# Mixture of experts on one core: token rows fetched and results added by indirect DMAs instead of selection matmuls

## The chip, the cores and the metric

The kernel runs on one core of a Trainium2 chip. The metric is the device time of one execution in microseconds (us), the median of several runs. PE is TensorE (PEld its weight loads), DVE is VectorE, ACT is ScalarE, POOL is GpSimd, SP is the engine whose queue issues most DMAs.

## The reference

A two-layer decoder trunk on 256 tokens of width 1024, in float32. Layer 0 mixes by gated linear attention and sliding-window attention and has a dense SwiGLU; layer 1 mixes by retention and sparse attention. The last step is the mixture of experts, and the change concerns it alone:

```python
def moe_swiglu(x, router_w, router_b, w_gate, w_up, w_down):
    logits = (x @ router_w).astype(jnp.float32) + router_b.astype(jnp.float32)
    top_val, top_idx = lax.top_k(logits, TOP_K)          # 2 of 8
    top_w = jax.nn.softmax(top_val, axis=-1)
    combine = jnp.sum(jax.nn.one_hot(top_idx, N_EXPERTS, dtype=jnp.float32) * top_w[..., None], axis=-2)
    out = jnp.zeros(x.shape, jnp.float32)
    for e in range(N_EXPERTS):
        out = out + combine[..., e:e + 1] * swiglu(x, w_gate[e], w_up[e], w_down[e])
    return out.astype(x.dtype)
```

Each expert has a hidden width of 3584. The result is added to the residual `h` and stored.

## The kernel before

Everything is written out by hand, engine by engine, with semaphores between the engines; nothing is scheduled by a planner. After layer 0, the mixer of layer 1 and the router, eight experts run one after the other (expert 0 apart, experts 1 to 6 in a hardware loop, expert 7 apart). An expert works only on the tokens that chose it: at most `CAP` = 96 slots at once. Experts with more tokens would be taken up again at the end (`MAX_MORE` further passes); in the profiled execution there are none.

**Products in three parts.** A float32 weight is split into an upper part `whi` (made by ACT, line 1388) and a remainder `wlo` (DVE, line 1977), and the activations likewise (`xehi`, `xelo`, `ehhi`, `ehlo`); a product is the three matmuls of lines 1043 to 1045. Weights arrive by DMA in slots of 2 MB, 21 for an expert, in a ring of 7 slots (SP, line 451). A slot has four quarters and `whi`, `wlo` four buffers, one for each quarter. So for each quarter: PE gives a buffer back, ACT splits, DVE makes the remainder, PE does six matmuls. SP loads a slot again once DVE has done its last quarter.

**One expert.** The hidden width is cut into seven slabs `j`. For each, PE does the gate slot, transposes the hidden rows of slab j-1 (`turn_hidden`, line 1059), does the up slot, and then the down slot of slab j-1. `ehrow` (DVE, line 2000) is silu(gate) times up. At the end it transposes slab 6, gathers the tokens of the next expert, and does the down slot of slab 6.

**Gather.** DVE makes a 0/1 matrix `pick` (line 1949: slot number equal to the token's rank in its expert) at slab 2 of the expert before. PE multiplies the rows `xn` of all tokens with it: 16 float32 matmuls of 96 columns (line 1023), which leaves the chosen tokens transposed in PSUM. DVE scales them into `xe` (line 1957), ACT makes `xehi` (1416), DVE `xelo` (1962), and the next expert can start.

**Scatter.** DVE makes `spreadw` (line 2006, the 0/1 matrix times the router's weight), PE transposes it (line 1090), DVE copies it out (line 2014). When expert i-1 is done, ACT copies its output to `osb` (line 1421). In slab 0 of expert i, behind the up slot, PE multiplies `osb` with `spreadwT` (line 1033, four matmuls of 512 columns), and DVE adds the two times 128 x 1024 results to `h` (line 1970). After expert 7 the same is done once more, and SP stores `h` (line 552) once DVE has signalled `moe_done` (line 2052).

Of the kernel before, what the change touches and what calls it, by code (L numbers as in the profile page):

```python
# [14 lines left out]
P = 128  # L15
# [62 lines left out]
CAP = 96  # L78
# [81 lines left out]
def build(nc, x, pos, consts, expert_consts, rowv, colv, w):  # L160
    with ExitStack() as ctx:
# [16 lines left out]
        con = sb("con", [P, NC])  # L178
        row = sb("row", [P, NR])
# [22 lines left out]
        mhalf = sb("mhalf", [P, 24])  # L202
        sm = sb("sm", [P, 512])
# [43 lines left out]
        spreadw = take("spreadw", [P, TT, CAP])  # L247
        spreadwT = take("spreadwT", [CAP, T])
# [4 lines left out]
        slots = take("slots", [NQ_MORE, MAX_MORE])  # L253

# [166 lines left out]
        moe_done = sem("moe_done")  # L421
        stored = sem("stored")
# [24 lines left out]
        def _(sp):  # L447
# [76 lines left out]

            def wait_split(i, r):

                sp.wait_ge(wlo_ready, i * 4 * MOE_SLOTS + 4 * (r + 1))
# [12 lines left out]
            sp.wait_ge(y_used, TT * N_EXPERTS)  # L540

            sp.wait_ge(list_ready, 1)
            with sp.If(any_item(sp) > 0):
                with sp.Fori(0, MAX_MORE) as k:
                    used, e, _ = item_of(sp, k)
                    i = k + N_EXPERTS
                    with sp.If(used > 0):
                        for r in range(MOE_SLOTS):
                            wait_split(i - 1 if r < RING else i, (r - RING) % MOE_SLOTS)
                            load_expert(e, r)  # L550
            sp.wait_ge(moe_done, 1)
            sp.dma_start(out.rearrange("(t p) n -> p t n", p=P), h[:, :, :]).then_inc(stored, 16)
            sp.wait_ge(stored, 16)
# [88 lines left out]
        def _(pe):  # L642
# [370 lines left out]
            mm(ps[1][:, 8:16], econ[:, D_ONE:D_ONE + P], chosen[:, 0, :], start=False, stop=True).then_inc(rank_done, 1)  # L1013
# [13 lines left out]
            def scatter(i):  # L1027

                pe.wait_ge(o_ready, 2 * i + 2)
                pe.wait_ge(spreadwT_ready, i + 1)  # L1030
# [6 lines left out]
            def expert(i, scatter_before, gather_next, more):  # L1037
                q0 = i * 4 * MOE_SLOTS

# [34 lines left out]
                for j in range(MOE_SLABS):  # L1074
# [3 lines left out]
                    if j == 1 and scatter_before:  # L1078
                        pe.wait_ge(y_used, i * 2)
# [3 lines left out]
                    if j == 0 and scatter_before:  # L1083
                        scatter(i - 1)
                    if j == 0 and more:
                        pe.wait_ge(y_used, i * 2)
                    if j == 3:
                        pe.wait_ge(spreadw_ready, i + 1)
# [3 lines left out]
                    if j == 1 and (scatter_before or more):  # L1092
# [4 lines left out]
                if gather_next:  # L1097
                    gather(i + 1, None)
# [3 lines left out]
            expert(0, False, True, False)  # L1102
# [14 lines left out]
            with pe.Fori(1, N_EXPERTS - 1) as i:  # L1117
                expert(i, True, True, False)
            expert(N_EXPERTS - 1, True, False, False)
            scatter(N_EXPERTS - 1)  # L1120
            with pe.If(any_item(pe) > 0):
                with pe.Fori(0, MAX_MORE) as k:
                    used, _, _ = item_of(pe, k)
                    with pe.If(used > 0):
                        i = k + N_EXPERTS
                        gather(i, i * 2)
                        expert(i, False, False, True)
                        scatter(i)
# [3 lines left out]
        def _(act):  # L1132
# [285 lines left out]
            def output(i):  # L1418
                act.wait_ge(quarter_used, (i + 1) * 4 * MOE_SLOTS)
                for half in range(2):  # L1420
# [6 lines left out]
            with act.Fori(1, N_EXPERTS - 1) as i:  # L1427
# [4 lines left out]
            with act.If(any_item(act) > 0):  # L1432
                with act.Fori(0, MAX_MORE) as k:
                    used, _, _ = item_of(act, k)
                    with act.If(used > 0):
# [3 lines left out]
                        output(i)  # L1439
# [3 lines left out]
        def _(dve):  # L1443
# [484 lines left out]
            for tt in range(TT):  # L1928
                for k, (src, dst) in enumerate(((chosen, comb), (rank, comb2))):
# [8 lines left out]
            link(V.scalar_tensor_tensor(rank[:, :, :], ps[1][:, 0:16].rearrange("p (t e) -> p t e", t=TT), 1.0, chosen[:, :, :],  # L1938
                                        ALU.add, ALU.mult))
            link(V.tensor_scalar(rank[:, :, :], rank[:, :, :], -1.0, None, ALU.add))  # L1940
# [4 lines left out]
            def make_pick(i, e, first, waits=True):  # L1945
                if waits:
                    dve.wait_ge(gather_done, i)
# [245 lines left out]
```

## Time and profile before

| what | value |
|---|---|
| runs (3) | 1589.99, 1595.11, 1595.14 us; median 1595.11 |
| profiled execution, first to last instruction | 1593.0 us |
| PE busy | 1518.2 us (95%) |
| PE weight loads busy | 1147.8 us (72%) |
| DVE busy | 1206.8 us (76%) |
| ACT busy | 1002.8 us (63%) |
| POOL busy | 29.9 us (2%) |
| DMA | 425.85 MB, mean 267 GB/s |
| shares of the chain that ended last | PE 92%, DVE 4%, ACT 1%, POOL 1% |

Instructions of one engine overlap in the trace (a matmul is shown with its whole passage through the array), so that the distance from start to start, not the duration, is what a matmul costs when PE is never idle. A number in brackets behind a timeline row is the idle time of the engine before it, and who ended it.

### The profile page before, as it was taken

The numbers are of one execution on the slowest core, as the hardware profiler recorded it, in microseconds if no ns is written. First come the engines' busy times: TensorE is split into PE (matmuls) and PEld (weight loads), VectorE is DVE, ScalarE is ACT, GpSimd is POOL, SyncE is SP. The second block draws the span as 40 slices with busy tenths as digits, with TensorE's granted clock in tenths as the row PEclk, the third lists the DMA queues.
The fourth block names the chain that finished last, engine by engine and source line by source line (L and its number), as shares of the span: only waits on it lengthen the run. The fifth ranks groups of instructions, "written<-read, shape, count | busy, mean of one in ns | idle before, by whom it ended". The sixth has DMA issues, their size and how long they took to land.

```text
span 1593.0 us, 20596 instructions
## 1 busy us (share of the span) xinstructions
PE 1518.2 (95%) x7519; PEld 1147.8 (72%) x7520; DVE 1206.8 (76%) x1356; ACT 1002.8 (63%) x1201; POOL 29.9 (2%) x25
## 2 busy tenths in 40 slices
PE   7978999999988899999999999999999999999996
PEld 5766999978866667767776776776776777777774
DVE  5555555455444579979989989989998998998995
ACT  5633444445223257858777777777777776776874
POOL 0110000001010000000000000000000000000000
PEclk9978999999956889999999999999999999999999
DMA  9272453356600369989999999998998998999960
GB/s 352 72 262 106 159 186 132 133 188 211 239 33 1 106 225 370 373 294 336 368 341 336 370 333 344 366 373 305 367 369 304 371 369 303 369 369 340 336 253 29
DMA packets 184285, 425.85 MB, mean 267 GB/s; under 512 B 5264, under 2 KB 13600, under 8 KB 184224
## 3 DMA queue, kind: packets, MB, share of 16 engines
q1 hardware_dynamic: 182464, 424.56, 72.9%
q8 instruction: 39, 0.64, 0.2%
q10 hardware_dynamic: 1760, 0.47, 0.1%
q14 instruction: 22, 0.18, 0.0%
HBM read 423.97 MB, written 1.05 MB: 267 GB/s over the span
## 4 chain that ended last, share of the span: by engine, by line
PE 92%; DVE 4%; issue 1%; ACT 1%; POOL 1%; DMA 0%; SPq 0%; DVEq 0%; ACTq 0%
PE ps L1043 20%; PE ps L1045 20%; PE ps L1044 20%; PE ps L801 3%; PE ps L799 3%; PE ps L800 3%; PE ps L731 2%; PE ps L675 2%; PE ps L1023 2%; PE ps L676 2%; PE ps L677 2%; PE ps L1033 2%; PE ps L783 1%; PE ps L785 1%; PE ps L784 1%
## 5 line engine op out<-in xcount | busy, mean ns | idle before, releaser
L1977 DVE TENSOR_TENSOR wlo<-ring,whi 128x1024 fp32r<-128x1024 f32 x672 | 813.2, 1223 | 84.7 <-ACT whi L1388 70.4
L1388 ACT ACTIVATE whi<-ring 128x1024 fp32r<-128x1024 f32 x672 | 713.6, 1065 | 217.4 <-PE ps L1045 217.4
L1043 PE MATMUL ps<-whi,xehi 128*96 128x512 f32 x896 | 360.0, 402 | 4.5 <-DVE xelo L1962 3.0
L1045 PE MATMUL ps<-wlo,xehi 128*96 128x512 f32 x896 | 355.1, 396 | 0.0
L1044 PE MATMUL ps<-whi,xelo 128*96 128x512 f32 x896 | 353.2, 394 | 0.0
L1043 PEld LDWEIGHTS ps<-whi,xehi 128*96 128x96 f32 x896 | 145.4, 162 | 65.0 <-DVE xelo L1962 3.1
L1045 PEld LDWEIGHTS ps<-wlo,xehi 128*96 128x96 f32 x896 | 145.2, 162 | 63.4
L1044 PEld LDWEIGHTS ps<-whi,xelo 128*96 128x96 f32 x896 | 145.9, 163 | 62.3 <-issue 1.9
L1043 PE MATMUL ps<-whi,ehhi 128*96 128x512 f32 x448 | 177.6, 396 | 2.5 <-DVE ehlo L1985 2.5
L1592 DVE TENSOR_TENSOR flo<-ring,fhi 128x1024 fp32r<-128x1024 f32 x82 | 100.1, 1224 | 102.4 <-ACT fhi L1224 102.4
L1045 PE MATMUL ps<-wlo,ehhi 128*96 128x512 f32 x448 | 175.9, 393 | 0.0
L1044 PE MATMUL ps<-whi,ehlo 128*96 128x512 f32 x448 | 175.4, 391 | 0.0
L1224 ACT ACTIVATE fhi<-ring 128x1024 fp32r<-128x1024 f32 x82 | 86.2, 1057 | 87.1 <-PE ps L801 35.2
L799 PE MATMUL ps<-xhi,fhi 128*128 128x256 f32 x352 | 99.1, 281 | 2.0 <-DVE xlo L1599 2.0
L801 PE MATMUL ps<-xhi,flo 128*128 128x256 f32 x352 | 99.4, 282 | 0.0
L800 PE MATMUL ps<-xlo,fhi 128*128 128x256 f32 x352 | 99.3, 282 | 0.0
L1043 PEld LDWEIGHTS ps<-whi,ehhi 128*96 128x96 f32 x448 | 72.2, 161 | 32.6 <-DVE ehlo L1985 2.7
L1045 PEld LDWEIGHTS ps<-wlo,ehhi 128*96 128x96 f32 x448 | 72.2, 161 | 31.6
L1044 PEld LDWEIGHTS ps<-whi,ehlo 128*96 128x96 f32 x448 | 72.4, 162 | 30.1
L1592 DVE TENSOR_TENSOR flo<-ring,pstage 128x1024 fp32r<-128x1024 f32 (+2 forms) x44 | 48.6, 1133 | 41.3 <-ACT pstage L1224 40.4
L675 PE MATMUL ps<-pstage,xhi 128*128 128x512 f32 (+2 forms) x176 | 68.6, 390 | 9.0 <-DVE flo L1592 6.9
L799 PEld LDWEIGHTS ps<-xhi,fhi 128*128 128x128 f32 x352 | 66.2, 188 | 2.6 <-DVE xlo L1599 2.4
(291 smaller groups left out, 1631.7 us busy)
## 6 DMA issues: line engine op xcount, KB each, us to landing
ring<-exp_w_gate_dram SPq DMA_DIRECT2D x56, 2048.0 KB, 7.7
ring<-exp_w_up_dram SPq DMA_DIRECT2D x56, 2048.0 KB, 7.7
ring<-exp_w_down_dram SPq DMA_DIRECT2D x56, 2048.0 KB, 8.0
ring<-ffn_w_gate_dram SPq DMA_DIRECT2D x5, 2048.0 KB, 8.8
ring<-ffn_w_up_dram SPq DMA_DIRECT2D x5, 2048.0 KB, 7.7
ring<-ffn_w_down_dram SPq DMA_DIRECT2D x5, 2048.0 KB, 7.8
ring<-w_in_o_dram SPq DMA_DIRECT2D x5, 2048.0 KB, 7.7
ring<-w_in_e_dram SPq DMA_DIRECT2D x3, 2048.0 KB, 18.1
```

Source lines behind the costliest of these rows:

```text
L675: mm(bank, a, w_hi[:, k, :], start=(q == k == 0), stop=False)
L676: mm(bank, a, w_lo[:, k, :], start=False, stop=False)
L799: mm(bank, whi_[:, k, :], xhi[:, k, :], start=(k == 0), stop=False)
L800: mm(bank, whi_[:, k, :], xlo[:, k, :], start=False, stop=False)
L801: last = mm(bank, wlo_[:, k, :], xhi[:, k, :], start=False, stop=(k == KC - 1))
L1043: mm(bank, hi, whi[:, q, cols], start=start, stop=False)
L1044: mm(bank, lo, whi[:, q, cols], start=False, stop=False)
L1045: return mm(bank, hi, wlo[:, q, cols], start=False, stop=stop)
L1224: A(upper(n), quarter(n, False), ACT.Copy).then_inc(upper_ready, 1)
L1388: A(whi[:, q, :], ring[:, place(n), q * 1024:(q + 1) * 1024], ACT.Copy).then_inc(whi_ready, 1)
L1592: V.tensor_tensor(quarter(n, True), quarter(n, False), upper(n), ALU.subtract).then_inc(lower_ready, 1)
L1977: V.tensor_tensor(wlo[:, q, :], ring[:, place(MOE + r), q * 1024:(q + 1) * 1024], whi[:, q, :].bitcast(F32), ALU.subtract).then_inc(wlo_re ...
```

## The change

`CAP` becomes 128, so an expert always works on 128 slots. Slots without a token of their own are filled with tokens that did not choose this expert, with weight 0, so that the 128 row numbers are all different. The rank of the tokens is formed so that this comes out.

**Gather.** The normalised rows `xn` are stored once to a DRAM tensor `xn_rows` (SP, before the loads of the rest of expert 0). At slab 3 PE multiplies `pick` with a two-column matrix `tok_w` (token number, weight of this expert), which gives for each slot its row number and weight (`index`). DVE copies them to `next_at` and `next_w`. POOL issues an indirect DMA that fetches the 128 rows into `xrows`. At the end of the expert, PE transposes them (`turn_rows`, eight transposes) where it had the gather matmuls. Expert 0 is still gathered by matmuls.

**Scatter.** `h` is stored to `out` before the experts. ACT scales the output of the expert by `slot_w` while it copies it to `osb`. POOL issues an indirect DMA from `osb` to the rows `slot_at` of `out` that adds to what stands there. `spreadw`, its transposes, the scatter matmuls and DVE's additions are left for the further passes alone. Before DVE overwrites `slot_w` and `slot_at` (slab 2), and before ACT overwrites `osb`, they wait for the DMA before (`scattered`). At the end SP waits for the eighth one, and stores nothing more.

```diff
-CAP = 96
+CAP = 128
...
+            sp.wait_ge(xn_ready, 4)
+            sp.dma_start(xn_rows.rearrange("(t p) n -> p t n", p=P), xn[:, :, :]).then_inc(xn_stored, 16)
+            sp.wait_ge(h_ready, 8)
+            sp.dma_start(out.rearrange("(t p) n -> p t n", p=P), h[:, :, :]).then_inc(base_stored, 16)
...
+            def index(i):
+
+                pe.wait_ge(pick_ready, i + 1)
+                for tt in range(TT):
+                    last = mm(ps[6][0:CAP, 0:2], pick[:, tt, :], tok_w[:, tt, :], start=(tt == 0), stop=(tt == 1))
+                last.then_inc(index_done, 1)
+
+            def turn_rows(i):
+
+                pe.wait_ge(rows_in, 16 * i)
+                for c in range(KC):
+                    last = nc.tensor.transpose(ps[4 + c // 4][:, c % 4 * CAP:(c % 4 + 1) * CAP],
+                                               xrows[:, c * P:(c + 1) * P], ident[0:CAP, 0:CAP])
+                last.then_inc(gather_done, 1)
...
-                    if j == 0 and scatter_before:
-                        scatter(i - 1)
...
+                    if j == 3 and gather_next:
+                        index(i + 1)
...
                 if gather_next:
-                    gather(i + 1, None)
+                    turn_rows(i + 1)
                 down(MOE_SLABS - 1)
...
             def output(i):
                 act.wait_ge(quarter_used, (i + 1) * 4 * MOE_SLOTS)
+                act.wait_ge(slot_ready, i + 1)
+                if not (isinstance(i, int) and i == 0):
+                    act.wait_ge(scattered, i * 16)
+                for half in range(2):
+                    A(osb[:, half * 512:(half + 1) * 512], ps[2 + half][0:CAP, :], ACT.Copy,
+                      scale=slot_w[:, 0:1]).then_inc(o_ready, 1)
...
+            def next_index(i):
+
+                dve.wait_ge(index_done, i + 1)
+                V.tensor_copy(next_w[:, :], ps[6][0:CAP, 1:2]).then_inc(index_ready, 1)
+                V.tensor_copy(next_at[:, :], ps[6][0:CAP, 0:1]).then_inc(index_ready, 1)
+
+            def this_index(i):
+
+                dve.wait_ge(index_ready, 2 * i + 2)
+                if not (isinstance(i, int) and i == 0):
+                    dve.wait_ge(scattered, 16 * i)
+                V.tensor_copy(slot_w[:, :], next_w[:, :]).then_inc(slot_ready, 1)
+                V.tensor_copy(slot_at[:, :], next_at[:, :]).then_inc(slot_at_ready, 1)
...
-                        if j == 0 and scatter_before:
-                            add_output(i - 1)
...
+                        if j == 2 and k is None:
+                            this_index(i)
                         if j == 2 and gather_next:
                             make_pick(i + 1, e + 1, first)
+                        if j == 3 and gather_next:
+                            next_index(i + 1)
...
+            def gather_rows(i):
+
+                pool.wait_ge(index_ready, 2 * i + 2)
+                nc.gpsimd.indirect_dma_start(out=xrows[:, :], out_offset=None, in_=xn_rows,
+                                             in_offset=bass.IndirectOffsetOnAxis(ap=next_at[:, 0:1], axis=0)
+                                             ).then_inc(rows_in, 16)
+
+            def scatter_add(i):
+
+                pool.wait_ge(o_ready, 2 * i + 2)
+                pool.wait_ge(slot_at_ready, i + 1)
+                nc.gpsimd.indirect_dma_start(out=out, out_offset=bass.IndirectOffsetOnAxis(ap=slot_at[:, 0:1], axis=0),
+                                             in_=osb[:, :], in_offset=None, compute_op=ALU.add
+                                             ).then_inc(scattered, 16)
```

PE at the end of an expert in the loop, before: the last matmuls of the down slot of slab 5, the transposes of slab 6 (`ehrow`), the gather, and the first matmuls of the down slot of slab 6.

```order
L1044 MATMUL ps<-whi,ehlo 96x512
L1045 MATMUL ps<-wlo,ehhi 96x512
L1057 REGISTER_ALU
L1059 MATMUL ps<-con,ehrow 128x96 x4
L1017 REGISTER_ALU
L1023 MATMUL ps<-pick,xn 128x96 x16
L1067 REGISTER_ALU
L1043 MATMUL ps<-whi,ehhi 96x512
```

The same place of PE now (lines of the changed kernel; `xrows` are the fetched rows).

```order
L1091 MATMUL ps<-whi,ehlo 128x512
L1092 MATMUL ps<-wlo,ehhi 128x512
L1104 REGISTER_ALU
L1106 MATMUL ps<-con,ehrow 128x128 x4
L1067 REGISTER_ALU
L1069 MATMUL ps<-con,xrows 128x128 x8
L1114 REGISTER_ALU
L1090 MATMUL ps<-whi,ehhi 128x512
```

Eight transposes stand where sixteen selection matmuls stood, and the outputs are 128 columns or rows wide.

PE behind the up slot of slab 0, before: the scatter of the expert before stands between the up slot of slab 0 and the gate slot of slab 1. Now the matmuls on both sides of it follow each other.

```order
L1043 MATMUL ps<-whi,xehi 96x512
L1044 MATMUL ps<-whi,xelo 96x512
L1045 MATMUL ps<-wlo,xehi 96x512
L1033 MATMUL ps<-osb,spreadwT 128x512 x4
L1043 MATMUL ps<-whi,xehi 96x512
L1044 MATMUL ps<-whi,xelo 96x512
```

DVE at slab 2 of an expert in the loop, before: between two stretches of `wlo`, it makes `ehrow` and `pick`.

```order
L1977 TENSOR_TENSOR wlo<-ring,whi 128x1024
L1996 REGISTER_ALU
L2000 TENSOR_TENSOR ehrow<-egate,ps 96x512
L1947 REGISTER_ALU
L1949 ISA
L1949 TENSOR_SCALAR pick<-con,rank 128x96
L1949 ISA
L1949 TENSOR_SCALAR pick<-con,rank 128x96
```

DVE at the same place now; the register instructions ahead of `ehrow` are as before.

```order
L2079 TENSOR_TENSOR ehrow<-egate,ps 128x512
L2025 ISA
L2027 REGISTER_ALU
L2028 COPY slot_w<-next_w 128x1
L2029 COPY slot_at<-next_at 128x1
L2010 REGISTER_ALU
L2011 ISA
L2011 COPY tok_w<-sm 128x2
L2014 ISA
L2014 TENSOR_SCALAR pick<-con,rank 128x128
L2014 ISA
L2014 TENSOR_SCALAR pick<-con,rank 128x128
```

Three small copies came in between `ehrow` and `pick`, the first two behind the wait for the accumulating DMA of the expert before.

## Rows read from the trace of the kernel before

**Rows 1.** The page: granted PE clock in 40 slices, tenths of full speed.
```profile
PEclk9978999999956889999999999999999999999999
```

**Rows 2.** One expert in the loop: busy time of engines, clock, DMA share, GB/s.
```profile
core 0: us, PE busy (x) PEld busy (x) DVE busy (x) ACT busy (x) POOL busy (x), PEclk, DMA share, GB/s
1071.82:1198.01 126.19, 126.19 (x576) 88.77 (x575) 114.22 (x111) 96.13 (x102) 0.00 (x0) 1.00 0.95 349
```

**Rows 3.** Line 1962, whose eight instructions precede the eight experts.
```profile
L1962 DVE TENSOR_TENSOR xelo<-xe,xehi x8: 958/959/960, 565.6 to 1450.4; 128x768 fp32r<-128x768 f32 x8
```

**Rows 4.** Groups by shape: a matmul of layer 0 whose weights are 128 wide.
```profile
L784 PE MATMUL ps<-flo,hhi 128*128 128x512 f32 x88 | 34.6, 393 | 0.0
```

**Rows 5.** Timeline of PE around the scatter (start us, us, engine line op).
```profile
1086.35 3.60 PE L1033 MATMUL ps<-osb,spreadwT 96*128 96x512 f32 x8
...
1090.02 0.39 PE L1044 MATMUL ps<-whi,xelo 128*96 128x512 f32 x1
```

**Rows 6.** Timeline of the end of expert 6, all engines.
```profile
1444.34 0.49 PE L1059 MATMUL ps<-con,ehrow 96*128 96x96 f32 x4
...
1444.67 3.74 PE L1023 MATMUL ps<-pick,xn 128*128 128x96 f32 x32
...
1446.77 0.55 DVE L1985 TENSOR_TENSOR ehlo<-ps,ehhi 128x384 fp32r<-128x384 f32 x1
...
1448.19 0.45 PE L1043 MATMUL ps<-whi,ehhi 128*96 128x512 f32 x1
1448.44 1.02 DVE L1957 TENSOR_TENSOR xe<-ps,col 128x384 f32<-128x384 f32 x2 [1.12 <-PE ps L1023]
...
1450.38 0.96 DVE L1962 TENSOR_TENSOR xelo<-xe,xehi 128x768 fp32r<-128x768 f32 x1 [0.91 <-ACT xehi L1416]
...
1453.79 0.39 PE L1043 MATMUL ps<-whi,xehi 128*96 128x512 f32 x1
```

**Rows 7.** Timeline of the end of expert 7 and of the kernel.
```profile
1570.53 0.49 PE L1059 MATMUL ps<-con,ehrow 96*128 96x96 f32 x4
...
1572.96 0.55 DVE L1985 TENSOR_TENSOR ehlo<-ps,ehhi 128x384 fp32r<-128x384 f32 x1
1573.56 0.48 PE L1043 MATMUL ps<-whi,ehhi 128*96 128x512 f32 x1 [2.54 <-DVE ehlo L1985]
...
1579.39 1.08 ACT L1421 ACTIVATE osb<-ps 96x512 f32<-96x512 f32 x2 [7.23 <-PE ps L1045]
...
1588.19 0.06 DVE L2052 MEMSET slots<- 16x5 f32 x1 [2.64 <-issue]
1588.29 0.40 SPq L552 DMA_DIRECT2D out_dram<-h  x1
```

**Rows 8.** Timeline of the start of expert 0.
```profile
556.41 0.57 PE L1013 MATMUL ps<-chosen,con 128*128 128x8 f32 x2
...
557.23 0.17 DVE L1940 TENSOR_SCALAR rank<-rank 128x16 f32<-128x16 f32 x1
```

**Rows 9.** Timeline at slab 2: DVE's first quarter behind `pick`, and its use by PE.
```profile
1121.63 3.49 DVE L1977 TENSOR_TENSOR wlo<-ring,whi 128x1024 fp32r<-128x1024 f32 x3
...
1123.77 0.39 PE L1043 MATMUL ps<-whi,xehi 128*96 128x512 f32 x1
```

**Rows 10.** DMA in one expert: GB/s in 40 slices; a weight load's KB and us to landing.
```profile
GB/s 391 14 221 412 364 388 394 219 83 407 315 408 358 403 347 365 361 370 400 339 410 307 401 342 395 345 341 377 368 406 375 397 305 399 373 376 391 304 406 379
...
ring<-exp_w_gate_dram SPq DMA_DIRECT2D x7, 2048.0 KB, 7.7
```

**Rows 11.** Timeline of layer 0: POOL and DVE at the same time.
```profile
71.72 3.91 POOL L2064 TENSOR_TENSOR sm<-sm,mhalf 128x20 f32<-128x20 f32 x1 [0.24 <-DVE sm L1489]
...
73.31 0.33 DVE L1497 TENSOR_TENSOR xn<-pr,trig 128x160 f32<-128x160 f32 x1
73.55 0.32 DVE L1498 TENSOR_TENSOR xn<-pr,trig 128x160 f32<-128x160 f32 x1
```

**Rows 12.** Loads of `x` in two halves of 0.5 MB: time to landing.
```profile
DMA to landing us min/median/max: 3.8/4.2/4.6
```

More of the change, by code:

```diff
@@ L178, in build @@
         con = sb("con", [P, NC])
+        row_at = here()
         row = sb("row", [P, NR])
@@ L1035, in scatter, with expert @@
                     last.then_inc(scatter_done, 1)
-            def expert(i, scatter_before, gather_next, more):
+            def expert(i, gather_next, k=None):
                 q0 = i * 4 * MOE_SLOTS
+                first = isinstance(i, int) and i == 0
                 def product(bank, hi, lo, q, n, start, stop):
@@ L1091, in expert @@
                         last.then_inc(spreadwT_done, 1)
-                    if j == 1 and (scatter_before or more):
+                    if j == 1 and not first:
                         pe.wait_ge(o_ready, i * 2)
@@ L1117, in _ @@
             with pe.Fori(1, N_EXPERTS - 1) as i:
[L1118 to L1120 removed]
+                expert(i, True)
+            expert(N_EXPERTS - 1, False)
             with pe.If(any_item(pe) > 0):
@@ L1125, in _ @@
                         i = k + N_EXPERTS
-                        gather(i, i * 2)
-                        expert(i, False, False, True)
-                        scatter(i)
+                        gather(i, k * 2 + 2)
+                        expert(i, False, k)
+                        scatter(i, k)
         @block.scalar
@@ L1426, in _ @@
             expert(0, False, True, True)
-            with act.Fori(1, N_EXPERTS - 1) as i:
+            expert(1, True, True, False)
+            with act.Fori(2, N_EXPERTS - 1) as i:
                 expert(i, True, True, False)
@@ L2049, in _ @@
                         next_tokens(i)
-                        expert(i, e, first, False, False)
-                        add_output(i)
-            V.memset(slots[:, :], 0.0).then_inc(moe_done, 1)
+                        expert(i, e, first, False, k)
+                        add_output(k)
+                V.memset(active[:, :], 0.0).then_inc(more_done, 1)
+            V.memset(cmx[:, :, :], 0.0).then_inc(moe_done, 1)
         @block.gpsimd
@@ L2097, in _ @@
             rsqrts(rstd[:, 6:8])
+            def gather_rows(i):
[9 more added lines that the diff above has]
+                                             ).then_inc(scattered, 16)
+            pool.wait_ge(xn_stored, 16)
+            pool.wait_ge(router_done, 1)
+            gather_rows(1)
+            pool.wait_ge(base_stored, 16)
+            scatter_add(0)
+            for i in range(1, N_EXPERTS):
+                if i + 1 < N_EXPERTS:
+                    pool.wait_ge(gather_done, i + 1)
+                    gather_rows(i + 1)
+                pool.wait_ge(scattered, 16 * i)
+                scatter_add(i)
 _WEIGHTS = ["w_in_e", "gla_gate_up", "w_out_e", "ffn_w_gate", "ffn_w_up", "ffn_w_down", "w_in_o",
```

107 lines of the change are left out of this document (72 added, 35 removed).

## The prediction, made before the changed kernel was run

> **What bounds the kernel now.** I went first to the busy times of each engine in one expert [rows 2]. The first instruction of line 1962 stands at 565.6 us and the last at 1450.4 [rows 3]: the experts take some 1,000 of the 1593 us. In one of them, 126.19 us long, PE is busy for all 126.19, DVE for 114.22 (91%), ACT for 96.13. DMA moves 349 GB/s with a busy share of 0.95, so it could be a second bound; its slices of some 3 us reach 404 to 412 and fall to 14 and 83 [rows 10], so the transfers run at about 405 GB/s and pause when the ring is full. Every weight load lands 7.7 us after its issue [rows 10], while the ring is seven slots of 126.19 / 21 = 6.01 us deep; a load is issued 42 us before DVE wants it and is there 34 us early. PE is the bound, and what is worth something is what takes PE out of its row of matmuls.
>
> The timeline shows two such places in each expert besides the hidden transposes. **The scatter** begins at 1086.35, and the second matmul behind it at 1090.02 [rows 5]. From 1448.19 to 1453.79 PE does 24 matmuls in 5.60 us, 0.233 each [rows 6]; so the scatter holds PE for 1090.02 - 1086.35 - 0.23 = 3.44 us. **The end of an expert**: the hidden transposes start at 1444.34, the gather at 1444.67, the down slot at 1448.19, that is 3.85 us from the transposes to the down slot [rows 6]. Expert 7 has no gather, and shows what lies under it: transposes at 1570.53, down slot at 1573.56, 3.03 us, with PE idle for 2.54 and released by `ehlo` [rows 7]. The chain there is the last quarter of PE, ACT's `whi`, DVE's `wlo`, then `ehlo`. The gather is for the greater part cover over a wait.
>
> **The change, term by term (us of the span).**
>
> Scatter, experts 1 to 7: 7 x -3.44 = **-24.1**. ACT's `osb` and its place stay. DVE loses the four additions behind it.
>
> End of experts 0 to 6. The eight transposes: four of 96 columns go from 1444.34 to 1444.67, 0.082 each [rows 6]; by width a 128-wide one is 0.110. So transposes of both kinds are over after 12 x 0.11 = 1.3 us, and PE then waits for `ehlo`. That is 128 columns wider; 384 columns took 0.55 us [rows 6], 512 at the same rate 0.13 more. So 3.03 + 0.13 = 3.16 instead of 3.85, 7 x -0.69 = **-4.8**. Whoever took the whole gather for removed would book 7 x (3.52 - 0.88) = -18.5 here. For expert 7, +0.13.
>
> Does the wait move on to the start of the next expert? With the rows turned at 1445.7, DVE can go on to `xe` as soon as `ehlo` is done, at 1447.45. `xe`, `xehi`, `xelo` took 1448.44 to 1451.34, 2.90 us [rows 6]; a third wider they take at most 3.87, so `xelo` is there at 1451.3, as before. The next `wlo` takes 3.49 / 3 = 1.16 to 1.23 us and is ready at 1452.5; PE wants it at 1453.79 - 0.69 = 1453.1. Margin 0.6, cost nothing; without it the excess times seven.
>
> Wider hidden transposes, 24 an expert outside that wait: 24 x 0.028 = 0.67, eight experts **+5.4**. `spreadw`'s two transposes leave: 8 x 2 x 0.11 = **-1.8**. `index` comes in seven times in the stream: two float32 products, as four passes, each priced by a 128-wide transpose (0.11), and a little for the change of kind: 0.55, between 0.2 and 1.0, **+3.9** (1.4 to 7).
>
> The main matmuls keep 512 columns but get 128-wide weights instead of 96. In layer 0 a matmul with 128-wide weights lasts 393 ns [rows 4], with 96-wide ones 0.39 us (the last of [rows 6]): **0**. If the 3 ns that rounding leaves were real, the 4032 of them (8 experts, 21 slots, 24 each) would give +12; I take nothing, since no row shows a difference.
>
> DVE at slab 2: three copies and a wait for the third come in ahead of `pick`. Such small operations cost 0.2 each at the router (0.17 and the step to the next [rows 8]); I take 0.6 for all. DVE's first quarter behind `pick` is ready at 1121.63 + 1.23 = 1122.86, PE wants it at 1123.77 [rows 9]: margin 0.91. Cost **0**; at the upper bound of four times 0.2 plus a wider `pick` of 0.15 it is still in the margin. The waits for `scattered` stand there and at `osb`, some 45 us or more behind the issue of that DMA; a weight load lands in 7.7. Cost 0.
>
> Start of expert 0: two more small products (0.57 for such a one [rows 8]), four or five more small operations of DVE in a chain at 0.2, and `xe`, `xehi`, `xelo` a third wider (up to +0.97): 0.9 + 0.8 + 0.8 = **+2.5** (1 to 4). The two stores of 1 MB ahead of the loads run while DMA has little to do.
>
> The end of the kernel. `osb` is complete at 1579.39 + 1.08 = 1580.47, and the span ends at 1593.0: 12.5 us for scatter, additions, DVE's branch (2.64 idle ahead of 1588.19) and the store (4.7 from 1588.29) [rows 7]. Now it is one indirect DMA. No row shows one. Its lower bound is a plain transfer of the same 0.5 MB, 4.2 us [rows 12]; the upper one twice the 4.7 of the store, since it reads and writes, plus 2 for POOL: 11.4. I take 7, nearer to the plain transfer with a start by software: 7 - 12.5 = **-5.5** (-8.3 to -1.1).
>
> The Trainium skill ("DMA: Bandwidth & Descriptors", Anatomy of one DMA) gives such a DMA about 2.0 us plus its bytes over 436 GB/s; by that estimate 3.2 us, and the sum would be 3.8 lower. No row here shows it.
>
> Sum: -24.1 - 4.8 + 0.1 + 5.4 - 1.8 + 3.9 + 2.5 - 5.5 = **-24.3**. The span of 1593.0 becomes 1568.7. The median of the runs is 2.1 above the span, which gives 1570.8; I write **1571**. With the bounds above (-6.8 and +9.0 us in sum) its own range is 1563 to 1580.
>
> **The rivals.**
>
> A. The indirect DMAs hold up DVE. POOL makes the descriptors of 15 transfers while DVE is at work on `wlo`, which reads two operands from SBUF, 91% of the time. If POOL's instruction shuts DVE out for its whole length d, PE loses d less the margin, about 1.2 (0.6 behind the start of an expert, 0.9 at slab 2). With d = 4 it is 15 x 2.8 = +42, and the kernel takes 1613; it decides from d = 2.8 on. For it: POOL is slow, 3.91 us for twenty powers. Against it: within that very instruction, DVE's operations with two operands from SBUF start at 73.31 and 73.55, 0.24 apart for 160 elements, undisturbed [rows 11]. Chance 0.10.
>
> The rule is that of the Trainium skill ("SBUF — State Buffer", Who interferes with whom): a VectorE instruction with two SBUF inputs contends with a GpSimd one that reads SBUF, and the one that comes later is blocked. By that rule, the trace disagrees in the one place where the two meet, though POOL may have read its few elements by then.
>
> B. PE waits at more places. The scatter and gather gave DVE and ACT time to catch up; without them the margins of 0.6 and 0.9 are gone if the small operations cost twice what I took. Two us an expert come back: -24 + 14 = -10, 1585. Against it: slabs 1 to 6 have no scatter, and PE doesn't wait in them [rows 2]. Chance 0.12.
>
> C. The end and what surrounds the program gain nothing: the accumulating DMA takes 12 us or more, or its queue costs time before the first instruction. 1577 to 1583. Chance 0.13.
>
> D. DMA becomes the bound. Two transfers of 0.5 MB in each expert make 45.1 MB; at 405 GB/s that is 111 us of the new 123, and only if an accumulating transfer takes the engines 16 us more (12 us of room and 34 us of lead over eight experts) would PE wait for weights, 1600 or more. Chance 0.04.
>
> E. No change, from parts of B and C together: 1587 to 1600, chance 0.04. A lower clock from PE's new waits belongs here: a wait of 2.54 us in expert 7 left the clock at full [rows 1, 7].
>
> **How the numbers follow.** Forecast 0.57, A 0.10, B 0.12, C 0.13, D 0.04, E 0.04. A measurement of this kernel tells 0.5%, 8 us, from no change. Faster by over 8 (below 1587): the forecast, B, C: 0.82. Within: E and the milder part of A: 0.08. Slower: the rest, 0.10. The range takes in B and C: 1562 to 1589; A and D lie above it.
>
> **What would show it.** In the trace of the changed kernel: an expert in the loop is 123.1 us long (126.19 - 3.44 - 0.69 + 0.67 - 0.22 + 0.55). PE has one idle time in it, about 1.9 us, ahead of the down slot of slab 6, ended by `ehlo`. The matmul with `whi` stays at 0.233 from start to start. DMA's share stays at or below 1. From the end of `osb` to the end of the span about 7 us. Wrong would be: idle time of PE ended by `wlo` at slabs 0 to 3, `wlo` longer than 1.23 while POOL's DMA runs, or ACT waiting for weights.

## The result and the profile after

| kernel | runs | median us | lowest to highest |
|---|---|---|---|
| before | 5 | 1595.11 | 1589.99 to 1597.55 |
| after | 5 | 1551.43 | 1549.17 to 1562.24 |

The ratio is 0.9736 (95% interval 0.9706 to 0.9766): 2.6% faster. The forecast was 1571 with a range from 1562 to 1589; the result lies 20 us below it, outside the range. The profiled execution of after is the slowest of its five (1562.24, span 1560.4), for the most part because of the granted clock ahead of the experts (below); so the stages are compared, not the ends.

First the granted clock, the eight instructions of `xelo`, which answer to [rows 1] and [rows 3], and one expert in the loop, which answers to [rows 2] (the columns are the same).

```profile
PEclk9988999999965769999999999999999999999999
```

```profile
L2041 DVE TENSOR_TENSOR xelo<-xe,xehi x8: 1225/1226/1227, 574.4 to 1427.0; 128x1024 fp32r<-128x1024 f32 x8
```

```profile
1064.04:1185.03 120.99, 119.20 (x546) 98.79 (x545) 112.44 (x108) 97.36 (x102) 2.81 (x2) 1.00 1.00 367
```

An expert takes 120.99 us instead of 126.19, 2.1 less than the 123.1 forecast. PE is no longer busy throughout: 1.8 us are idle. DVE fell by 1.8, DMA's share rose from 0.95 to 1.00. From the first `xelo` to the end of the span it is 986.0 us, before 1027.4: the change is worth 41.4 there. Ahead of the first `xelo`, 574.4 stands against 565.6. In this stretch the clock was at 1.2 GHz for 133.3 us in sum, against 123.2 in the profile of before (added up from the clock's records, up to the first `xelo`); over all profiles of this study, in which the kernels are nearly alike there, the first `xelo` stands between 556 and 574 and this sum between 96 and 133. Two kernels with the same instructions in the experts as after (one has them in another order) show how much that is: order_hhl and shift256 (below) have their first `xelo` at 563.4 and 574.3, and take 985.8 us from there to the end, both.

The end of an expert, all engines, which answers to [rows 6]:

```profile
1058.59 0.60 PE L1106 MATMUL ps<-con,ehrow 128*128 128x128 f32 x4
...
1059.02 1.04 PE L1069 MATMUL ps<-con,xrows 128*128 128x128 f32 x8
1059.76 0.58 ACT L1438 ACTIVATE ehhi<-ps 128x512 fp32r<-128x512 f32 x1
1061.03 0.69 DVE L2064 TENSOR_TENSOR ehlo<-ps,ehhi 128x512 fp32r<-128x512 f32 x1
...
1061.63 1.28 DVE L2036 TENSOR_TENSOR xe<-ps,col 128x512 f32<-128x512 f32 x2
...
1061.85 0.49 PE L1090 MATMUL ps<-whi,ehhi 128*128 128x512 f32 x1 [1.79 <-DVE ehlo L2064]
```

From the transposes to the down slot 1061.85 - 1058.59 = 3.26 us (before 3.85), with 1.79 of idle time ended by `ehlo`. This is the wait forecast at 3.16 and 1.9.

The stretch that was not forecast. PE does the up slot of slab 1, the down slot of slab 0 and the gate slot of slab 2, 72 main matmuls with nothing between them. Here are the first and the last of them (start, duration), of after and then of before at the same point of its program:

```profile
1084.10 0.47 PE L1090 MATMUL ps<-whi,xehi 128*128 128x512 f32 x1
...
1100.30 0.40 PE L1092 MATMUL ps<-wlo,xehi 128*128 128x512 f32 x1
```

```profile
1095.63 0.45 PE L1043 MATMUL ps<-whi,xehi 128*96 128x512 f32 x1
...
1112.11 0.39 PE L1045 MATMUL ps<-wlo,xehi 128*96 128x512 f32 x1
```

The last one lasts 0.40 and 0.39 us, which tells nothing. The distance from the first start to the last is 16.20 us after and 16.48 before, 0.28 less over 71 steps. The mean of all direct steps (start of a main matmul to the start of the next, experts 2 to 6) is 0.2271 us against 0.2314: 4.3 ns. The durations moved as well, by less than the 0.01 us of a timeline; the page has their means in ns (before, then after):

```profile
L1045 PE MATMUL ps<-wlo,xehi 128*96 128x512 f32 x896 | 355.1, 396 | 0.0
```

```profile
L1092 PE MATMUL ps<-wlo,xehi 128*128 128x512 f32 x896 | 351.5, 392 | 0.0
```

The end of the kernel, which answers to [rows 7]:

```profile
1550.99 1.26 ACT L1467 ACTIVATE osb<-ps,slot_w 128x512 f32<-128x512 f32 x2 [7.21 <-PE ps L1092]
1553.01 1.57 POOL L2194 DMA_INDIRECT out_dram<-osb,slot_at  x1 [117.84 <-ACT osb L1467]
```

`osb` is complete at 1552.25 and the span ends at 1560.4: 8.2 us, forecast 7, before 12.5. The two kinds of indirect DMA, the accumulating one first (duration on POOL, then us from issue to landing):

```profile
L2194 POOL DMA_INDIRECT out_dram<-osb,slot_at x8: 1566/1600/2502, 702.7 to 1553.0; - x8
...
DMA to landing us min/median/max: 6.1/10.3/10.7
```

```profile
L2186 POOL DMA_INDIRECT xrows<-xn_rows_dram,next_at x7: 1218/1222/1311, 638.5 to 1369.3; - x7
...
DMA to landing us min/median/max: 7.3/7.9/8.6
```

### The profile page after: what moved, and what is told of

It is laid out like the page before. It is cut to its first block, busy times and chain, and to the rows that moved or that the text cites. A ratio compares the mean times of both kernels' runs of the same rounds, so it can differ in the third digit from the quotient of the medians.

```text
span 1560.4 us, 20093 instructions
## 1 busy us (share of the span) xinstructions
PE 1472.5 (94%) x7307; PEld 1238.2 (79%) x7308; DVE 1194.3 (77%) x1344; ACT 1012.2 (65%) x1201; POOL 52.3 (3%) x41
## 4 chain that ended last, share of the span: by engine, by line
PE 90%; DVE 5%; ACT 2%; issue 1%; POOL 1%; DMA 0%; POOLq 0%; SPq 0%; DVEq 0%; ACTq 0%
PE ps L1090 20%; PE ps L1092 20%; PE ps L1091 20%; PE ps L828 3%; PE ps L829 3%; PE ps L830 3%; PE ps L760 2%; PE ps L704 2%; PE ps L705 2%; PE ps L706 2%; PE ps L1106 1%; PE ps L812 1%; PE ps L813 1%; PE ps L814 1%; PE ps L792 1%
## 5 line engine op out<-in xcount | busy, mean ns | idle before, releaser
L2056 DVE TENSOR_TENSOR wlo<-ring,whi 128x1024 fp32r<-128x1024 f32 x672 | 812.3, 1224 | 65.5 <-ACT whi L1431 16.5
L1090 PE MATMUL ps<-whi,xehi 128*128 128x512 f32 x896 | 355.7, 397 | 4.9 <-DVE xelo L2041 3.4
L1092 PE MATMUL ps<-wlo,xehi 128*128 128x512 f32 x896 | 351.5, 392 | 0.0
L1091 PE MATMUL ps<-whi,xelo 128*128 128x512 f32 x896 | 350.7, 391 | 0.0
L1090 PEld LDWEIGHTS ps<-whi,xehi 128*128 128x128 f32 x896 | 169.5, 189 | 38.9 <-DVE xelo L2041 3.5
L1092 PEld LDWEIGHTS ps<-wlo,xehi 128*128 128x128 f32 x896 | 169.1, 189 | 35.9
L1091 PEld LDWEIGHTS ps<-whi,xelo 128*128 128x128 f32 x896 | 169.6, 189 | 33.8
L1090 PE MATMUL ps<-whi,ehhi 128*128 128x512 f32 x448 | 176.2, 393 | 15.0 <-DVE ehlo L2064 15.0
L1092 PE MATMUL ps<-wlo,ehhi 128*128 128x512 f32 x448 | 174.7, 390 | 0.0
L1091 PE MATMUL ps<-whi,ehlo 128*128 128x512 f32 x448 | 174.6, 390 | 0.0
L1090 PEld LDWEIGHTS ps<-whi,ehhi 128*128 128x128 f32 x448 | 84.2, 188 | 33.9 <-DVE wlo L2056 12.1
```

Of the source, the lines that this page charges most:

```text
L1090: mm(bank, hi, whi[:, q, cols], start=start, stop=False)
L1091: mm(bank, lo, whi[:, q, cols], start=False, stop=False)
L1092: return mm(bank, hi, wlo[:, q, cols], start=False, stop=stop)
L2056: V.tensor_tensor(wlo[:, q, :], ring[:, place(MOE + r), q * 1024:(q + 1) * 1024], whi[:, q, :].bitcast(F32), ALU.subtract).then_inc(wlo_re ...
```

## The experiments

All times are medians; "72 matmuls" is the distance of the two rows shown above, taken at the same point of each program, "expert" is from one `xelo` to the next in the middle of the loop, and "rest" is from the first `xelo` to the end of the span, so without the stretch in which the clock varies. Ratios are against runs of before made beside each kernel (medians 1593.58 to 1599.91). "Place" is where the stationary rows (`xehi`, `xelo`, `ehhi`, `ehlo`) start relative to the moving rows (`whi`, `wlo`), in bytes modulo 256, worked out from the allocation.

| kernel | columns, distance of stationary rows | place | 72 matmuls | expert | rest |
|---|---|---|---|---|---|
| before | 96, 384 B | 0 and 128 in turn | 16.48 | 126.19 | 1027.4 |
| cap128 | 128, 512 B | 0 | 16.21 | 124.86 | 1016.3 |
| pad128 | 96, 512 B | 0 | 16.39 | 125.54 | 1022.2 |
| after | 128, 512 B | 0 | 16.20 | 120.99 | 986.0 |
| dma96 | 96, 384 B | 0 and 128 in turn | 16.47 | 122.2 | 999.1 |
| dma112 | 112, 448 B | 0, 192, 128, 64 | 16.51 | 122.8 | 1002.8 |
| scatter_only | 128, 512 B | 0 | 16.21 | 121.63 | 991.7 |
| order_hhl | 128, 512 B | 0 | 16.20 | 120.99 | 985.8 |
| stride136 | 128, 544 B | steps of 32 | 16.58 | 123.5 | 1009.9 |
| shift128 | 128, 512 B | 128 | 16.65 | 123.7 | 1006.4 |
| shift256 | 128, 512 B | 0 (256 off) | 16.21 | 120.99 | 985.8 |
| shift_both | 128, 512 B | 0 | 16.23 | 121.05 | 988.2 |

### Which part of the change brings what

**dma96**: the changed kernel with 96 slots.

```diff
-CAP = 128
+CAP = 96
```

> The changed kernel with 96 slots. If width or address count: step 0.231, and against the kernel before only what the DMAs save: scatter 7 x 3.44, end of an expert 7 x 0.8, the end of the kernel 5, less index 2 and start 2: about 1563. If the indirect DMAs as such made the step shorter, it is 0.227 here and the time about 1545.

Measured: 1570.08 us (4 runs, 1562.66 to 1574.27), ratio 0.9836 (0.9780 to 0.9893). This is 7 above what was expected for this kernel. In its profile the clock fell to 1.2 GHz for 3.41 us at PE's wait for `ehlo` in two experts of the loop, which take 123.7 instead of 122.2 for it, and once more in expert 7; the profile of after has no such fall at this wait (1.8 us long there, 1.97 here). An undisturbed expert is 4.0 shorter than before. The terms of the prediction without its wider tiles (-3.44 for the scatter, -0.82 at the end of an expert, about -0.2 for `spreadw`'s transposes, +0.55 for `index`) give 3.9. That the time is so near to the forecast of 1571 is luck: that one has 5.4 us for wider transposes in it, which this kernel doesn't do.

**cap128**: the kernel before with 128 slots and its matmuls left as they were.

```diff
-CAP = 96
+CAP = 128
```

> The kernel before with 128 slots for each expert instead of 96, and nothing else (selection matmuls, no indirect DMA; spreadw and spreadwT moved to the room of the row constants). In the changed kernel the three matmuls of a product started every 0.227 us, before every 0.231, over 4032 of them 17.5 us. If the width of the expert's tiles, or the place in SBUF that comes with it, makes the difference, the step is 0.227 here too: 17 us less for that, some 7 more for wider transposes and for the start, about 1585. If it is the absence of other work on PE or of DVE's additions, the step stays at 0.231 and the time is 1600.

Measured: 1579.55 (7 runs, 1577.46 to 1586.67), ratio 0.9915 (0.9884 to 0.9945). A third more rows in every gather, transpose and product make the kernel 15 us faster, with the expert at 124.86. In the profiles, from the first `xelo` on, it is 11.1 (1016.3 against 1027.4); the rest lies ahead of the experts, where the clock varies. Nothing of the DMAs is in it, and the step is 0.2272, in after 0.2271: the gain comes from the main matmuls, by the 128 columns or by the place of the rows that comes with them. Over 4032 matmuls it is 17 us, of which the wider transposes and gathers take back some 6.

**scatter_only**: the changed kernel with the gather of experts 1 to 7 by matmuls again.

```diff
-                    turn_rows(i + 1)
+                    gather(i + 1, None)
```

> The changed kernel, but the tokens of experts 1 to 7 are gathered by the matmuls with pick again (no rows fetched); only the results go by the accumulating DMA. If the gather was cover over the wait for ehlo: PE's idle time at the end of an expert is gone, the gather takes its 3.5 us, and an expert is 0.6 us longer than in the changed kernel, the whole 4 us (1555). If the gather's time was to be had in full: 2.6 us an expert, 18 in all (1570).

Measured: 1562.51 (4 runs, 1556.96 to 1565.69), ratio 0.9790 (0.9738 to 0.9843), expert 121.63. PE at the end of an expert, and the expert:

```profile
1055.44 0.60 PE L1106 MATMUL ps<-con,ehrow 128*128 128x128 f32 x4
1055.88 3.74 PE L1054 MATMUL ps<-pick,xn 128*128 128x128 f32 x32
```

```profile
1062.07:1183.70 121.63, 121.63 (x570) 101.40 (x569) 112.45 (x109) 97.19 (x102) 1.54 (x1) 1.00 0.99 364
```

PE is busy for the whole 121.63, and the sixteen gather matmuls of two passes each are there (3.74 us); without them the expert is 0.64 shorter. (The 0.64 was expected, the time of 1555 wasn't; from the first `xelo` on it is 5.7 more than after, 991.7.) The gather was for the greater part cover over the wait for `ehlo`, as the prediction had it.

### What shortens the main matmuls

**pad128**: before, with 96 slots, but the tiles' rows 512 bytes apart.

```diff
-        xehi = take("xehi", [P, KC, CAP], F32R)
+        xehi = take("xehi", [P, KC, 128], F32R)[:, :, 0:CAP]
```

(and `xelo`, `ehhi`, `ehlo` likewise)

> The kernel before with 96 slots, but the tiles xehi, xelo, ehhi, ehlo are laid out for 128 and the first 96 columns used, so that they start at the addresses of the changed kernel. If the addresses count, the step is 0.227 and the time 1595 - 17 = 1578. If the width of the weights counts, the step is 0.231 and the time 1595.

Measured: 1594.56 (10 runs, 1586.54 to 1597.86), ratio 0.9989 (0.9966 to 1.0011), so no difference in time that the runs can tell; 72 matmuls 16.39 and a step of 0.2300, about a third of the way from 0.2314 to 0.2271 and neither of the two that were expected. With 96 columns, rows 512 bytes apart at equal place bring 1.4 ns of the 4.3.

**stride136** and **dma112**: the changed kernel with rows 136 elements apart, and with 112 slots.

```diff
-        xehi = take("xehi", [P, KC, CAP], F32R)
+        xehi = take("xehi", [P, KC, 136], F32R)[:, :, 0:CAP]
```

```diff
-CAP = 128
+CAP = 112
```

> The changed kernel (128 slots), but the rows of the tiles xehi, xelo, ehhi, ehlo are 136 elements apart, so that the 128-wide weights no longer start 512 bytes apart. If the width alone counts, the step stays at 0.227 us; if the addresses count as well, it goes back to 0.231 and an expert is 2.1 us longer (123.1).

> The changed kernel with 112 slots. Matmuls with 96-wide weights started every 0.2314 us, with 128-wide ones every 0.2271. If the step falls with the width, it is about 0.229 here; if only full width has the short step, 0.231; if all beyond 96 have it, 0.227. Hidden transposes stand between 0.082 and 0.109 each.

Measured: 1575.03 and 1572.54 (one run each), 72 matmuls 16.58 and 16.51. All 128 columns with rows 544 bytes apart lose the whole gain: the width alone isn't it either. The change needed both.

**order_hhl**: the three products of after in the order that layer 0 has.

```diff
-                    mm(bank, lo, whi[:, q, cols], start=False, stop=False)
-                    return mm(bank, hi, wlo[:, q, cols], start=False, stop=stop)
+                    mm(bank, hi, wlo[:, q, cols], start=False, stop=False)
+                    return mm(bank, lo, whi[:, q, cols], start=False, stop=stop)
```

> The changed kernel, but the three matmuls of a product in the order of layer 0: upper with upper, then the same weights with the remainder, then the lower weights. Layer 0 has 128-wide weights too and a step of 0.231 in the kernel before and in the changed one. If the order (same weights twice running) makes that, the step is 0.231 here and an expert 123.1 us; if not, 0.227 and 121.0.

Measured: 1551.01 (one run), 16.20. The order doesn't matter in the experts. Layer 0 has 128-wide weights too, and its steps are 0.231 in after as in before, so something else had to differ there.

**shift128**, **shift256**, **shift_both**: after, with an unused tile that moves the stationary tiles by 128 or 256 bytes against the moving ones, or both together by 128.

```diff
+        take("gap", [P, 32])
         xehi = take("xehi", [P, KC, CAP], F32R)
```

```diff
+        take("gap", [P, 64])
         xehi = take("xehi", [P, KC, CAP], F32R)
```

```diff
+        take("gap", [P, 32])
         whi = take("whi", [P, 4, 1024], F32R)
```

> The changed kernel with 32 unused elements (128 bytes of each partition) ahead of the four expert tiles xehi, xelo, ehhi, ehlo. Their rows still start 512 bytes apart and a weight load still takes a whole row of 128 columns, but they no longer start at the same place within 512 bytes as the moving weight tiles whi and wlo. If the short step between main matmuls comes from whole 512-byte rows alone, the mean step stays 0.227 us and an expert 121.0 us. If it wants weights and moving operand at the same place within 512 bytes, the step is 0.231 us and an expert 123.1 us (504 products of 4.3 ns more), the time about 1567 to 1572 us.

> The changed kernel with a gap of 64 elements (256 bytes) between the moving tiles and the stationary tiles. If only equal places within 512 bytes give the short step, it is 0.231 to 0.233 us, an expert 123.1 to 123.8 us. If equal places within 256 bytes are enough, the step is 0.227 us.

> The changed kernel with the gap of 32 elements (128 bytes) ahead of whi instead of ahead of xehi: the weight tiles and the moving tiles of the experts move together and stand at the same place within 512 bytes, at another one than in the changed kernel. If their place relative to each other decides, the step is 0.227 us and an expert 121.0 us. If a certain absolute place decides, it is 0.231 to 0.233 us and an expert 123.1 to 123.8 us, as in shift128.

Measured (one run each): 1578.64, 1562.06, 1557.28 us. No instruction differs from after. PE over the 72 matmuls of shift128, and its expert:

```profile
1089.66 0.48 PE L1091 MATMUL ps<-whi,xehi 128*128 128x512 f32 x1
...
1106.31 0.40 PE L1093 MATMUL ps<-wlo,xehi 128*128 128x512 f32 x1
```

```profile
1069.08:1192.90 123.82, 122.03 (x546) 98.91 (x545) 112.68 (x109) 97.39 (x102) 2.82 (x2) 1.00 0.99 364
```

16.65 us instead of 16.20, and the expert 2.7 to 2.8 longer: 128 bytes of address take back the whole gain of the wider tiles (2.2 an expert) and somewhat more. That the time is 27 above after is only in part this; from the first `xelo` on it is 20.4. The expert of shift256 at the same point:

```profile
1063.96:1184.95 120.99, 119.20 (x546) 98.73 (x545) 112.42 (x109) 97.33 (x102) 2.81 (x2) 1.00 1.00 373
```

Equal to after. So with 128 columns the place relative to each other decides between the short step and a longer one: 0 and 256 bytes apart it is short, 128 apart it isn't. Moving both kinds by 128 bytes changes next to nothing (shift_both, 0.2273). shift256 and shift_both take 11 and 6 us more than after; with an expert of the same length, that lies for the most part ahead of the first `xelo`.

### The best version

**early**: after, with the last hidden transposes and `turn_rows` one quarter sooner, ahead of the last quarter of slab 5's down slot, so that `ehlo` is made under it. Slab 6 gets tiles of its own, `ehhi2` and `ehlo2`, in the room of `h`; ACT and DVE do them ahead of the last two quarters.

```diff
+                        if early and j == MOE_SLABS - 2 and f == 3:
+                            turn_hidden(MOE_SLABS - 1)
+                            if gather_next:
+                                turn_rows(i + 1)
...
-                turn_hidden(MOE_SLABS - 1)
-                if gather_next:
-                    turn_rows(i + 1)
+                if not early:
+                    turn_hidden(MOE_SLABS - 1)
```

> The changed kernel; at the end of an expert PE transposes slab 6 and the fetched rows one quarter earlier, ahead of the last quarter of the down slot of slab 5, with a second pair of ehhi and ehlo in the room of h, and ACT and DVE make them ahead of the last two quarters of the down slot of slab 6. If the idle time ahead of that slot (2.06 us in the changed kernel, 2.85 in expert 7) is latency of ehlo, it goes: 119.2 us an expert, 7 x 1.8 + 2.6 = 15 us less than the changed kernel, some 1537. If DVE is at its limit there and the wait only moves to the start of the next expert, an expert stays at 120.5 or more and the gain is under 5.

> The kernel of the run early once more, for a comparison with early_aligned on one chip and for a longer series: about 1538 us, an expert in the loop 119.1 us, a step of 0.227 us in the experts and 0.231 us in layer 0.

Measured: 1537.99 (4 runs, 1534.74 to 1543.10), ratio 0.9654 (0.9624 to 0.9684); once more as early2: 1535.93 (6 runs, 1534.37 to 1541.14), ratio 0.9642 (0.9613 to 0.9670). PE and the expert in early2:

```profile
1165.16 0.60 PE L1110 MATMUL ps<-con,ehrow 128*128 128x128 f32 x4
1165.59 1.04 PE L1072 MATMUL ps<-con,xrows 128*128 128x128 f32 x8
1166.38 0.48 PE L1094 MATMUL ps<-whi,ehhi 128*128 128x512 f32 x1
```

```profile
1051.39:1170.50 119.11, 119.11 (x546) 98.68 (x545) 112.15 (x110) 97.19 (x102) 2.82 (x2) 1.00 1.02 379
```

The wait is gone, and with it 1.88 us an expert. DMA's share of 1.02 costs nothing yet: PE is busy throughout.

**early_aligned**, **early_phase**, **all_phase**: early with the tiles of layer 0 and layer 1 at multiples of 512 bytes; with only `ehhi2` and `ehlo2` moved; and with everything that TensorE reads there at the ring's place.

```diff
+        def align512(name):
+            n = -nc.sbuf_base % 512
+            if n:
+                sb(name, [P, n // 4])
```

```diff
-        ehhi2 = nc.alloc_sbuf_tensor_at("ehhi2", [P, 4, CAP], F32R, offset=h_at)
+        ehhi2 = nc.alloc_sbuf_tensor_at("ehhi2", [P, 4, CAP], F32R, offset=h_at + 288)
```

```diff
-            n = -nc.sbuf_base % 512
+            n = (ring_at - here()) % 512
```

> The kernel of the run early, with gaps so that the tiles of layer 0 and layer 1 outside the experts (row blocks, transposed inputs, their weights) all start at multiples of 512 bytes and their rows are multiples of 512 bytes apart. If place within 512 bytes sets the step, the 512-column matmuls of layer 0, which also take 128-wide weights and step 0.231 us in every kernel so far, step 0.227 us and the kernel is 3 to 6 us below early. If only the spacing of the rows matters, or something else in layer 0, they stay at 0.231 us and the time is that of early, about 1538 us.

> The kernel of the run early with the second pair of hidden tiles, ehhi2 and ehlo2, 288 bytes later in h's room, which puts them at the same place within 512 bytes as whi and wlo (in early they stand 288 bytes off, and the last eight microseconds of an expert in the loop step 0.2306 us against 0.2275 elsewhere). If the relative place decides, those last matmuls fall to 0.227 us and an expert from 119.11 to about 118.9 us; else nothing changes.

> The kernel of the run early with gaps that put every tile that TensorE reads in layer 0, the ring of loads, and all expert tiles at one place within 512 bytes. If the relative place within 512 bytes decides whatever the distance of the rows, layer 0's 512-column matmuls step 0.227 us instead of 0.231 to 0.233 us and the time is 3 to 6 us below early, about 1531 us; if rows exactly 512 bytes apart are needed as well (layer 0's stationary rows are 1024 bytes apart), layer 0 stays and the time is about 1535 us.

Measured, early_aligned: 1541.01 (6 runs, 1533.52 to 1546.41), ratio 0.9664 (0.9630 to 0.9698); layer 0 stays at 0.230 to 0.233. The stationary tiles were moved to multiples of 512 bytes, and the ring, which holds some of the moving tiles of layer 0, was left where it is. One thing here doesn't fit a rule for single matmuls: the tiles `fhi` do stand at the place of `hhi` and `hlo` in this kernel, and the matmuls of the down product that read them still step 0.2333 and 0.2299, with one that reads the ring between them. The short step was seen only where all tiles of such a stream share one place.

early_phase: 1532.34 (one run). In early, the 24 matmuls that read `ehhi2` and `ehlo2`, 32 bytes off modulo 256, step 0.2333; now 0.2267. 24 x 6.6 ns is 0.16 us, and the expert falls from 119.11 to 118.94.

all_phase: 1535.61 (6 runs, 1527.28 to 1537.60), ratio 0.9606 (0.9577 to 0.9634). Four tiles of layer 0's down product, 48 steps, in after and then in all_phase:

```profile
201.79 0.39 PE L812 MATMUL ps<-fhi,hhi 128*128 128x512 f32 x1
...
212.89 0.28 PE L828 MATMUL ps<-xhi,fhi 128*128 128x256 f32 x1
```

```profile
198.84 0.40 PE L825 MATMUL ps<-fhi,hhi 128*128 128x512 f32 x1
...
209.74 0.28 PE L841 MATMUL ps<-xhi,fhi 128*128 128x256 f32 x1
```

11.10 us against 10.90, 0.2313 and 0.2271 a step: layer 0 gets the short step as well, with stationary rows 1024 bytes apart. The ratio of all_phase is the lowest of all, but its interval overlaps that of early2, so only the steps show this gain, not the time (about 1531 was expected for it).

## Why the prediction was right and wrong

The mechanism was right in the terms of the DMAs, and one term was mis-sized: **the main matmuls, taken at 0, measured at 4032 x -4.3 ns = -17.3 us**. With it the forecast of 1570.8 would have been 1553.5, against 1551.4. That this is within 2 us is partly luck. From the first `xelo` to the end the profile has 41.4 less; without the matmuls' 17.3 that is 24.1, where the prediction's terms for this stretch give 26.8.

- **The scatter** (-24.1) and **the end of an expert** (-4.8, 3.16 us from transposes to down slot): measured 3.26, so 7 x -0.59 = -4.1. In one expert -5.20 were measured, where the terms give -3.1 and the matmuls 504 x -4.3 ns = -2.2. In dma96, where the matmuls have their old step, an undisturbed expert is 4.0 shorter, and the terms give 3.9.
- **The main matmuls.** The prediction compared durations, 393 ns in layer 0 with 0.39 [rows 4, 6], saw no difference and weighed only a loss, +12. The step that failed is this comparison: layer 0's 128-wide matmuls were no model of the new ones. Their stationary rows stand at another place modulo 256 than their moving rows (32 bytes off those in the ring, by the allocation), the new ones at the same. Reading distances in the place of durations wouldn't have saved it: in before, layer 0 steps 0.2313 and the experts 0.2314. Of the 4.3 ns, 1.4 came with 96 columns at equal place (pad128) and the other 2.9 with 128 columns there; why more columns step faster stays open. all_phase shows these instructions of layer 0 at 0.2271. The range missed for the same reason, since this term had no bound on the side of a gain. (The lower end of the prediction's own range is 1570.8 - 6.8 = 1564, not 1563; it changes nothing.) The Trainium skill ("TensorE: Matmul & The Clock Gate", Step-by-step: what each phase is for) has it that loading the next weights takes no SBUF read bandwidth from the running matmul; shift128 and shift256 have the same instructions at 0.2328 and 0.2271: the step does depend on how the two stand to each other, which this sentence leaves no room for. Whether it is their reads that meet, no run shows.
- **Wider hidden transposes** (+5.4) and **`index`** (+3.9): four transposes take 1058.59 to 1059.02, 0.108 each, as forecast; `index` took 0.36 instead of 0.55, 7 x -0.19 = -1.3 against the forecast. `xelo` at the start of an expert and the first `wlo` were in time, but for expert 1: where the loop is entered, PE waits 0.55 us for `slots` and 1.53 for `wlo`, in before as in after.
- **DVE at slab 2** (0): the three copies took 0.20 in sum (1109.50 to 1109.70), where 0.6 had been taken. PE did not wait.

```profile
1109.50 0.15 DVE L2028 COPY slot_w<-next_w 128x1 f32<-128x1 f32 x1
1109.57 0.14 DVE L2029 COPY slot_at<-next_at 128x1 uint32<-128x1 uint32 x1
1109.63 0.16 DVE L2011 COPY tok_w<-sm 128x2 f32 x1
1109.70 0.48 DVE L2014 TENSOR_SCALAR pick<-con,rank 128x128 f32<-128x128 f32 x2
```

- **Start of expert 0** (+2.5). From the reciprocal of the router to `xelo`, after:

```profile
559.60 0.17 DVE L1974 RECIPROCAL sm<-sm 128x2 f32<-128x2 f32 x1
...
574.36 1.23 DVE L2041 TENSOR_TENSOR xelo<-xe,xehi 128x1024 fp32r<-128x1024 f32 x1 [1.12 <-ACT xehi L1459]
```

and before:

```profile
553.52 0.17 DVE L1920 RECIPROCAL sm<-sm 128x2 f32<-128x2 f32 x1
...
565.55 0.96 DVE L1962 TENSOR_TENSOR xelo<-xe,xehi 128x768 fp32r<-128x768 f32 x1 [0.91 <-ACT xehi L1416]
```

  14.76 against 12.03: +2.7, but not all of it is the change's. The clock was at 1.2 GHz for 11.3 us of this stretch after and for 8.6 before. pad128, which starts expert 0 with the instructions of before, takes 13.45 with 11.2 us at 1.2 GHz; against that the change costs 1.3, near the lower bound of 1.
- **The end of the kernel** (-5.5, 7 us): 8.2, so -4.3. The accumulating DMA landed 6.1 us after its issue, and 0.76 passed between `osb` and the issue. The estimate of 3.2 us from the Trainium skill ("DMA: Bandwidth & Descriptors", Anatomy of one DMA) is below both kinds of indirect DMA here. So rival C fell as well.
- **Rival A** (POOL holds up DVE) fell: with 15 indirect DMAs `wlo` has a mean of 1224 ns and a longest of 1228, before 1223 and 1229. The rule of the Trainium skill that gave the rival ("SBUF — State Buffer", Who interferes with whom) speaks of POOL instructions that read SBUF; no slowed DVE instruction shows it here.
- **Rival B** (more waits) fell: one wait an expert, the one forecast, besides those at the entry of the loop, which before has too. **Rival D**: weights landed 9.8 us after issue instead of 7.7 and DMA's share rose to 1.00 to 1.02, and PE did not wait for them; the transfer was closer to the bound than the "at or below 1" of the forecast.
- **Rival E** named a lower clock behind PE's waits: seen in some experts of dma96, dma112 and stride136, 3.4 us at 1.2 GHz each, worth 1.5 us an expert. In after it isn't seen at the new waits, though those of stride136 are as long (1.79 us); what decides it isn't shown. One such fall stands at 703.9 us, at the entry of the loop, and one at the same place in before (694.9).

## What to carry to other kernels

Read what a matmul costs from start to start over a long stretch; two decimals of a timeline's durations can't show a change of 2% that is worth 17 us in 4032 of them. And ask whether the matmuls that serve as a model have their tiles at the same places. Where float32 matmuls with a fresh stationary tile of 128 columns each stand back to back, let stationary and moving rows start at the same place modulo 256 bytes: it costs a gap in the allocation. What looks like work removed may have been cover (PE is busy 119.20 us of an expert in after and 121.63 in scatter_only, 2.4 less, and 0.64 came in), and the wait under it is then worth its own change: here it gave 1.9 us an expert.

## What the runs showed of the hardware

- The step of a 512-column float32 matmul with a weight load each is 0.2271 us with 128 columns at equal place modulo 256 bytes (after, shift256), 0.2328 at 128 bytes off (shift128), 0.2333 at 32 off (the last 24 matmuls of an expert in early), 0.2323 with places that change (stride136), and about 0.231 to 0.233 in layer 0, whose stationary rows are 32 bytes off the ring's. With 96 columns at equal place it is 0.2300 (pad128); why that isn't 0.2271 is open, and the size of the step at distances other than these was not measured. Neither was the cause behind the place: no run shows what waits for what inside TensorE or SBUF.
- An indirect DMA of 128 rows of 4 KB holds POOL for 1.22 us (gather) and 1.60 us (accumulate), and lands in 7.9 and 10.3 us beside weight loads; the accumulating one alone in 6.1 (after).
